# Pooling products one unit later and two norm activations two units later in the projection of a hybrid decoder

**Profiler page.** One profiled execution on the slowest core, in us unless ns is written; L12 is line 12 of the kernel. 1 busy time (PEld: TensorE's weight loads), 2 busy tenths in 40 slices (PEclk: granted clock), 3 DMA queues, 4 the chain that ended last, 5 costly groups with the idle time before them and its releaser, 6 DMA issues. The chain is left out here.

```text
span 1894.0 us, 24981 instructions
## 1 busy us (share of the span) xinstructions
PE 1732.8 (91%) x9202; PEld 1387.4 (73%) x9202; DVE 897.5 (47%) x1721; ACT 517.2 (27%) x1309; POOL 550.8 (29%) x750
## 2 busy tenths in 40 slices
PE   6899987879889999999989998787889899999998
PEld 5788764445678888888877887544547788888887
DVE  4248256763454434344324555568535444444433
ACT  2112243546422111111111223354562221111102
POOL 0466111532031222222316371026212222121313
PEclk7999986989899999999999999788898999999999
DMA  6651041445422222222246212226372122222223
GB/s 213 223 178 45 1 126 56 167 146 202 133 89 74 73 78 89 89 89 89 89 148 231 90 45 55 72 89 217 128 244 69 50 84 89 89 89 89 89 89 134
DMA packets 107961, 210.25 MB, mean 111 GB/s; under 512 B 28160, under 2 KB 37168, under 8 KB 103360
## 3 DMA queue, kind: packets, MB, share of 16 engines
q1 hardware_dynamic: 92976, 141.52, 22.2%
q0 software_dynamic: 13824, 67.12, 10.2%
q10 hardware_dynamic: 1040, 0.00, 0.0%
HBM read 199.93 MB, written 17.06 MB: 115 GB/s over the span
## 5 line engine op out<-in xcount | busy, mean ns | idle before, releaser
L550 PE MATMUL ps<-xt,ring 128*128 128x260 f32 x1536 | 353.2, 390 | 8.8 <-DVE xt L708 8.8
L550 PEld LDWEIGHTS ps<-xt,ring 128*128 128x128 f32 x1536 | 293.9, 194 | 55.2 <-issue 9.9
L2206 ACT ACTIVATE tt<-ps 128x260 f32<-128x260 f32 x108 | 41.8, 387 | 355.4 <-PE ps L2102 236.2
L2206 ACT ACTIVATE scr<-ps 128x260 f32<-128x260 f32 x108 | 41.8, 387 | 352.9 <-PE ps L2102 227.4
L644 ACT ACTIVATE tt<-ps 128x520 f32<-128x520 f32 x48 | 28.9, 603 | 311.2 <-PE ps L550 311.2
L728 DVE TENSOR_REDUCE big<-tt 128x128 f32<-128x1024 f32 x32 | 61.0, 1933 | 104.2 <-POOL tt L789 55.7
L1509 DVE TENSOR_REDUCE small<-ps 128x1 f32<-128x512 f32 (+3 forms) x128 | 56.8, 485 | 87.4 <-PE ps L1353 87.3
L2148 POOL TENSOR_TENSOR x_fm<-x_fm,scr 128x260 f32<-128x260 f32 x60 | 50.7, 845 | 157.8 <-DVE scr L2361 54.1
L2148 POOL TENSOR_TENSOR x_fm<-x_fm,tt 128x260 f32<-128x260 f32 x58 | 47.9, 827 | 164.4 <-DVE tt L2361 71.2
L1368 PEld LDWEIGHTS ps<-cst,xt 128*128 128x128 f32 x328 | 39.0, 153 | 75.8 <-ACT xt L1431 48.2
L1368 PE MATMUL ps<-cst,xt 128*128 128x128 f32 x328 | 65.6, 314 | 29.6 <-ACT xt L1431 21.2
(11 more groups left out here) (431 smaller groups left out, 3565.7 us busy)
## 6 DMA issues: line engine op xcount, KB each, us to landing
ring<-in_w_up SPq DMA_DIRECT2D x16, 2048.0 KB, 8.2
ring<-in_w_down SPq DMA_DIRECT2D x16, 2048.0 KB, 7.8
ring<-in_w_in SPq DMA_DIRECT2D x15, 2048.0 KB, 8.8
ring<-in_state_win_k SPq DMA_DIRECT2D x2, 2048.0 KB, 8.3
ring<-in_state_win_v SPq DMA_DIRECT2D x2, 2048.0 KB, 9.9
ring<-in_w_out SPq DMA_DIRECT2D x4, 1024.0 KB, 6.4
ring<-in_w_out SPq DMA_DIRECT2D x8, 512.0 KB, 9.2
out_s_win_k<-in_state_win_k SPq DMA_DIRECT2D x2, 2044.0 KB
```

Source lines behind the costliest of these rows:

```text
L550: ins = pe.matmul(self.ps[:, 2 * (u % 2) + half, 0:H], w[:, k, f * P:(f + 1) * P], self.xtv[:, k, half * H:(half + 1) * H], start=(k == 0) ...
L2206: act.activation(tmp(u, j), bank(u, 0), ACT.Copy).then_inc(done, 1)
```

**Starting point.**

- median of 3 runs: 1895.54 us (1895.12 to 1901.56)
- profiled execution: 1895.75 us, span 1894.0 us
- TensorE (PE) busy: 1732.8 us, 91% of the span
- VectorE (DVE) busy: 897.5 us, 47%
- GpSimd (POOL) busy: 550.8 us, 29%
- ScalarE (ACT) busy: 517.2 us, 27%
- products of the projection, L550: 353.2 us, 1536 records
- ScalarE's wait for the variances, L673, first layer: 9.5 us, ended at 155.5 us

**Task.**

```python
for l in range(DEPTH):                       # two layers
    pr = project(rms_norm(xp, norm1_g[l]), pos_p, w_in[l], ...)   # 512 prompt tokens
    ...                                      # the same for 8 sample tokens
# project:
    cols = jnp.split(xn @ w_in, cuts, axis=-1)
    nsa_qk = lambda a, g: rope(rms_norm(hd(a), g), pos, ROT_DIM, ROPE_THETA)
    # 'n_q', 'c_k', 's_k', 'w_k' go through nsa_qk: an RMS norm per head of 64
# the compressed branch, also on the paged caches of the sample group:
def compress(k, w_pos, w_phi):               # blocks of 32 tokens
    kb = k.reshape(k.shape[0], -1, BLK_CMP, *k.shape[2:])
    return jnp.einsum('bnjgd,jd,de->bnge', kb, w_pos, w_phi)
```

**Patch.** The constant `C_FROM` goes from 5 to 6: the pooling products, and with them the copy of the pooled items, the mapping products and their copy, come one unit later in TensorE's and ScalarE's order. The two norm activations leave the block of unit 12 (`TAIL`) and stand at the end of unit 14.

```diff
-        C_ITEMS, C_FROM = 2 * NB, 5
+        C_ITEMS, C_FROM = 2 * NB, 6
...
                             act.activation(e_rg[0:n, t, :], pj[0:n, t, R_G:R_G + 256], ACT.Exp, scale=-1.0
                                            ).then_inc(exps, 1)
+                    if u == TAIL + 2:
                         act.wait_ge(var_ready, 1)
                         act.activation(rs, ms, ACT.Ln).then_inc(root, 1)
                         act.wait_ge(root, 1)
```

**Effect.** New time over old: 0.9927, so faster.

The changed kernel takes 1883.83 us (median of 8 runs, 1879.04 to 1891.03) against 1898.45 us of the kernel before in the same session (8 runs, 1895.12 to 1901.56). The ratio is 0.9927 with a 95% interval of 0.9906 to 0.9948, that is 13.9 us less (9.9 to 17.8 us). The profiled execution took 1879.55 us.

A forecast was written before the change was run, and what follows sets the result against it. TensorE was taken to bound the projection; vanished waits (11.1 us) and slow units (3.8 us) summed to 14.9 us less, with nothing more from freeing ScalarE, giving 1880.5 us, range 1877 to 1886.5 us.

The forecast's parts named there:

- The waits: Unit 5, pooling products: TensorE's waits for two block sums, 6.5 and 4.6 us, both vanish, 11.1 us together.
- The slow unit: Unit after the wait: 9.49 and 8.68 us against 7.18 us, read as lower granted clock; 2.3 + 1.5 = 3.8 us vanish.
- gives nothing more: ScalarE's norm wait: the old hold cost TensorE almost nothing, so removing it gives no further gain.
- The keys behind unit 19: Last tile's key transposes: root about 150.5 us, GpSimd about 5 and TensorE 9 us earlier, at most about 1 us new wait per layer.
- The slower side that was named: Root two whole units (15.1 us) later, nothing earlier: keys some 10.7 us late per layer, kernel about 1917 us; slower: 0.03.

**Why the prediction was right.**

**The main cause.** The kernel got faster because TensorE no longer waits at unit 5 of the projection, the sixth of its 24 blocks of products, for two block sums of VectorE that the pooling products read, and because the unit behind that wait no longer runs in part at half clock. The two projections went from 210.7 and 207.3 us to 201.1 and 200.7 us in the traces, 16.3 us together; the measured gain is 13.9 us (9.9 to 17.8 us), whose interval holds both this and the 14.9 us forecast. The time forecast, 1880.5 us within 1877 to 1886.5 us, stands against a measured 1883.83 us. Both edits are needed for it: the pooling products moved alone took 1896.08 us (3.0 us less; the interval goes from 6.5 less to 0.2 more), the norm activations alone 1896.12 us (0.6 us less; from 2.8 less to 1.7 more).

**The waits, forecast at 11.1 us.** They were 6.5 and 4.6 us and are gone in both layers. With a unit of work in between, the second sum ends at 81.90 us and the pooling products start at 82.06 us. This is only 0.16 us to spare, so one unit is just enough in the first layer; in the second there are 3.45 us. The price itself varies: in the trace of the kernel with the norm activations moved alone the waits were 5.1 and 3.5 us, 2.5 us less together, since VectorE's sums came about 1 us earlier in each projection. The trace before is at the late end: counted from the start of the second projection, the second sum is there after 51.7 us in it and after 50.6 to 50.8 us in the seven other traces; in the first projection it is there after 53.2 to 53.5 us in five traces and after 54.2 to 54.4 us in three, the one before among them. Against that trace the change takes 13.5 us out of the projections, against the trace before 16.3 us.

**The slow unit, forecast at 3.8 us.** The unit behind the wait took 9.49 and 8.68 us instead of 7.18 us. That was read as a lower granted clock after idle time, and it holds. The kernel before, by stretches from the wait on (columns: us, busy time of PE, PEld, DVE, ACT, POOL, granted clock, DMA share, GB/s):

```profile
75.10:82.40 7.30, 0.78 (x4) 0.67 (x4) 3.81 (x2) 0.76 (x3) 6.83 (x4) 0.85 0.56 212
82.40:84.50 2.10, 2.10 (x7) 1.72 (x7) 0.92 (x1) 0.00 (x0) 1.94 (x2) 0.50 0.56 213
84.50:86.50 2.00, 2.00 (x6) 1.54 (x5) 1.00 (x1) 0.00 (x0) 1.98 (x2) 0.50 0.50 115
86.50:88.50 2.00, 2.00 (x9) 1.70 (x8) 1.42 (x1) 0.00 (x0) 1.83 (x3) 0.87 0.37 152
88.50:90.50 2.00, 2.00 (x11) 1.72 (x10) 0.53 (x1) 0.00 (x0) 2.00 (x1) 1.00 0.75 227
```

TensorE had 0.78 us of work in 7.30 us; then the granted clock is 0.50, the 1.2 GHz level, while it works without a gap, and comes back to 1.00 (2.4 GHz) within the unit. In the kernel after, the same stretch has 1.00 throughout. When ten products were put into the old wait and nothing else was changed, the unit behind it fell from 9.49 and 8.68 us to 7.26 us in both layers, so idle time made it slow. The term measures 2.2 + 1.4 = 3.6 us, against the 7.26 us that the unit takes after the change. The Trainium skill says in "TensorE: Matmul & The Clock Gate", section "What's actually happening", that the array's clock has two rates, and that it is at the lower one by default and after idle time, and at the higher one when it is kept busy. This trace agrees: 0.50 behind the gap, 1.00 again in the stretch from 88.50 us on, after work without a gap.

**What the sum left out.** 11.1 + 3.6 us leave 1.6 us of the 16.3 us in the traces. Part of it is that the pooling records themselves were slow and came in two pairs in the gap: 0.41 and 0.64 us in the first layer, where the four take 0.53 us together when no wait parts them.

**Moving the norm activations "gives nothing more": only half right.** The forecast held that ScalarE's wait for the variances of the head norms had cost TensorE almost nothing, so that ending it would give nothing. It was argued from the kernel before, in which ScalarE's hold of 9.5 us ended at 155.5 us, before TensorE needed its copies. Alone, the move indeed gives nothing (ratio 0.9997, 0.9985 to 1.0009, and the same 146.5 us of projection behind the slow unit, in both layers). But once the pooling is moved, TensorE comes to the end of unit 14 about 9.5 us earlier and the variances only about 6.8 us earlier. With the pooling moved alone ScalarE waited 12.58 us, TensorE stood 2.01 us behind it, and the next unit took 8.87 instead of 7.18 us; each projection was 3.9 us longer than with both edits. So the second edit is worth nothing by itself and, in the traces, 7.8 us behind the first one, and the two halves don't add up: this step of the forecast judged an edit in the old schedule, not in the one that the other edit makes. The sum came out because it assumed that no new wait would appear, which is what the second edit sees to.

**The keys behind unit 19.** There TensorE transposes the keys, which GpSimd finishes with the roots that the moved activations make. The forecast was a root at about 150.5 us, with GpSimd about 5 us and TensorE about 9 us earlier and at most 1 us of new wait. The Ln came at 149.89 us, GpSimd was 5.7 us and TensorE 9.85 us earlier, the keys were done 0.20 us before TensorE's last group, and there was no wait. The slower side that was named needed the root two whole units later; with the pooling two units later instead of one, the keys did come 5.6 us after TensorE, the unit behind the wait took 10.31 us in the first layer and 8.86 us in the second, and the kernel took 1903.76 us, 0.4% more than before.

**What stays open.** The code outside the projection took 1475.3 to 1489.1 us in eight profiled executions, with a granted clock that falls at other places in the attention from one execution to the next. It took 1475.9 us before and 1476.1 us after, so the profiled gain owes nothing to it. With the pooling moved alone it took 1489.1 us, 13 us more, but that profiled execution was the slowest of the kernel's ten, 4.5 us above their median; over the ten the time goes from 1885.80 us at a mean granted clock of 0.944 to 1900.53 us at 0.933. The median of that kernel fell by only 3.0 us (by the interval between 6.5 less and 0.2 more), although its projections are 8.5 us shorter than in the trace before. They are 5.7 us shorter than in the trace with the norm activations moved alone, and that the interval holds. Since the trace before has the block sums of its second layer later than the seven other traces, the smaller figure is the more likely one; whether anything beyond noise is left to explain is not settled. Adding products to the changed kernel to make its projections as long gave the same median, 1896.05 against 1896.08 us, but a rest of 1477.1 us in the profiled execution.

**What to carry to other kernels.**

Where the busiest engine waits for another one at the first item of a pipeline, move its request back by as many units as the missing time asks for and no more; here one unit had 0.16 us to spare in one layer and 3.45 us in the other and was worth 16.3 us of projection in the traces, while a second unit used up slack elsewhere and cost 15.8 us of it. Then follow the engine that now runs early to the next place where it meets the others: a hold that was hidden before can come to the surface, as ScalarE's did. Price a wait of TensorE by its length and by the slow unit behind it.

**What the runs showed of the hardware.**

A short wait of TensorE was enough to bring the granted clock down: after 2.01 us without work, between units that kept it busy, the clock was 0.50 in the unit behind it, and the unit took 1.7 us longer. Over all traces the slow unit cost 1.3 to 3.0 us behind waits of 2.0 to 6.5 us in total, and its price did not follow the length of the wait: behind 5.6 us it was 3.0 us in one layer and 1.6 us in the other (10.31 and 8.86 us against 7.28 us). So the shortest wait, of 2.01 us, paid nearly as much for the clock as for itself.
